# First norm's modulation computed as rows on four column groups, weights loaded ahead of the tokens, root taken per token block

## The diff under test

The silu of the condition, padded with zeros to 32 columns, becomes the stationary operand, and the weights the moving one, 512 columns at a time. The eight 128-row pieces of a weight group go to four groups of 32 array columns, two pieces each, and leave four partial sums in partitions 0, 32, 64, 96 (and one up, for the second condition). They are copied to SBUF, and a matmul against a 0/1 matrix `pick` adds the four and turns the result to columns. All four weight groups have buffers of their own and are loaded ahead of x. Variance, root, reciprocal and scaling are done per token block, each before the evictions of that block, in the programs of ScalarE and VectorE.

```diff
         @block.sync
             for g in range(MOD_FIRST):
-                if g >= WRING:
-                    sp.wait_ge(w_used, g - WRING + 1)
-                sp.dma_start(wmod[:, g % WRING], io["w_mod"][g]).then_inc(w_in[g % WRING], 16)
-                if g < 2:
-                    for t in range(5 * g, 5 * g + 5):
-                        sp.dma_start(x[:, t], io["x"][t * P:(t + 1) * P, :]).then_inc(x_in[t], 16)
+                sp.dma_start(wmod[:, g], io["w_mod"][g]).then_inc(w_in[g], 16)
+            for t in range(TILES):
+                sp.dma_start(x[:, t], io["x"][t * P:(t + 1) * P, :]).then_inc(x_in[t], 16)
...
         @block.scalar
-            for t in range(TILES):
-                act.wait_ge(x_in[t], 16)
-                act.activation(junk[:, :], x[:, t], ACT.Square, accum_out=stat[:, 0, t:t + 1]).then_inc(squares, 1)
-                act.wait_ge(squares, t + 1)
-            act.wait_ge(dve_own, 1)
-            act.activation(stat[:, 2], stat[:, 1], ACT.Sqrt).then_inc(std_set, 1)
-            act.wait_ge(mod_half, 2)
-            for n in range(0, 24, 2):
-                feature_evac(act, c, tp, turned, act_evac, n, 0, c.y)
+            act.wait_ge(pad_set, 1)
+            act.activation(cpad[:, :, 0:2], cc[:, :, :], ACT.Silu).then_inc(cond_wide, 1)
+            for g in range(0, MOD_FIRST, 2):
+                act.wait_ge(summed, g + 1)
+                act.activation(rows[:, g], p_rows[:, 0], ACT.Copy).then_inc(rows_act, 1)
+            for m, tiles in enumerate(tiles_of):
+                for t in tiles:
+                    act.wait_ge(x_in[t], 16)
+                    if t:
+                        act.wait_ge(squares, t)
+                    act.activation(junk[:, :], x[:, t], ACT.Square, accum_out=stat[:, 0, t:t + 1]).then_inc(squares, 1)
+                act.wait_ge(var_set, m + 1)
+                cols = slice(tiles[0], tiles[-1] + 1)
+                act.activation(stat[:, 2, cols], stat[:, 1, cols], ACT.Sqrt).then_inc(std_set, 1)
+                if m == 0:
+                    act.wait_ge(mod_half, 2)
+                for n in range(KD * m, KD * m + KD, 2):
+                    feature_evac(act, c, tp, turned, act_evac, n, 0, c.y)
...
         @block.vector
-            dve.wait_ge(squares, TILES)
-            dve.tensor_scalar(stat[:, 1], stat[:, 0], 1.0 / D, NORM_EPS, ALU.mult, ALU.add).then_inc(dve_own, 1)
-            dve.wait_ge(std_set, 1)
-            dve.reciprocal(stat[:, 1], stat[:, 2]).then_inc(dve_own, 1)
-            dve.wait_ge(dve_own, 2)
-            for t in range(TILES):
-                dve.tensor_scalar(x[:, t], x[:, t], stat[:, 1, t:t + 1], None, ALU.mult).then_inc(x_scaled, 1)
-            dve.wait_ge(w_used, MOD_FIRST)
+            dve.wait_ge(ident_set, 2)
+            dve.tensor_reduce(pick[:, :], c.ident[:, :].rearrange("p (l s) -> p s l", l=LANES)[:, 0:2], AX.X, ALU.add).then_inc(pick_set, 1)
+            for g in range(1, MOD_FIRST, 2):
+                dve.wait_ge(summed, g + 1)
+                dve.tensor_copy(rows[:, g], p_rows[:, 1]).then_inc(rows_dve, 1)
+            dve.wait_ge(gathered, MOD_FIRST)
...          # mod and gain as before
-            for n in range(1, 24, 2):
-                feature_evac(dve, c, tp, turned, dve_evac, n, 0, c.y)
+            for m, tiles in enumerate(tiles_of):
+                cols = slice(tiles[0], tiles[-1] + 1)
+                dve.wait_ge(squares, tiles[-1] + 1)
+                dve.tensor_scalar(stat[:, 1, cols], stat[:, 0, cols], 1.0 / D, NORM_EPS, ALU.mult, ALU.add).then_inc(var_set, 1)
+                dve.wait_ge(std_set, m + 1)
+                dve.reciprocal(stat[:, 1, cols], stat[:, 2, cols]).then_inc(inv_set, 1)
+                dve.wait_ge(inv_set, m + 1)
+                for t in tiles:
+                    dve.tensor_scalar(x[:, t], x[:, t], stat[:, 1, t:t + 1], None, ALU.mult).then_inc(x_scaled, 1)
+                for n in range(KD * m + 1, KD * m + KD, 2):
+                    feature_evac(dve, c, tp, turned, dve_evac, n, 0, c.y)
...
         @block.tensor
+            def modulation_rows(g):
+                pe.wait_ge(w_in[g], 16)
+                if g >= 2:
+                    pe.wait_ge(rows_act if g % 2 == 0 else rows_dve, g // 2)
+                for k in range(KD):
+                    lane = k % LANES
+                    mm = pe.matmul(p_rows[32 * lane:32 * lane + 32, g % 2], cpad[:, k], wmod[:, g, k],
+                                   start=(k < LANES), stop=(k >= KD - LANES))
+                mm.then_inc(summed, 1)
+            def modulation_columns(g):
+                pe.wait_ge(rows_act if g % 2 == 0 else rows_dve, g // 2 + 1)
+                for j in range(4):
+                    mm = pe.matmul(c.pm[:, 4 * g + j, :], rows[:, g, j * P:(j + 1) * P], pick[:, :], start=True, stop=True)
+                mm.then_inc(gathered, 1)
             for g in range(MOD_FIRST):
-                pe.wait_ge(w_in[g % WRING], 16 * (g // WRING + 1))
-                modulation(pe, c, g, wmod[:, g % WRING]).then_inc(w_used, 1)
+                modulation_rows(g)
+                if g >= 1:
+                    modulation_columns(g - 1)
+            modulation_columns(MOD_FIRST - 1)
             for n in range(24):
                 feature_turn(pe, c, x, tp, turned, act_evac, dve_evac, x_scaled, n)
-def modulation(pe, c, g, w):
-    for j in range(4):
-        for k in range(KD):
-            mm = pe.matmul(c.pm[:, 4 * g + j, :], w[:, k, j * P:(j + 1) * P], c.cs[:, k, :], start=(k == 0), stop=(k == KD - 1))
-    return mm
```

More of the change, by code:

```diff
@@ L127, in phase_a @@
         sem = semaphores(nc, ctx)
-        WRING = 3
+        LANES = 4
         x = sb("a_x", [P, TILES, D])
-        wmod = sb("a_wmod", [P, WRING, KD, 512])
+        wmod = sb("a_wmod", [P, MOD_FIRST, KD, 512])
         cc = sb("a_cc", [P, KD, 2])
+        cpad = sb("a_cpad", [P, KD, 32])
+        pick = sb("a_pick", [P, 2])
+        rows = sb("a_rows", [P, MOD_FIRST, 512])
         junk = sb("a_junk", [P, D])
         stat = sb("a_stat", [P, 3, TILES])
+        p_rows = ctx.enter_context(nc.psum_tensor("a_p_rows", [P, 2, 512], F32))
         tp = ctx.enter_context(nc.psum_tensor("a_tp", [P, 4, 512], F32))
-        consts_in, ident_set, cond_silu = sem("a_consts_in"), sem("a_ident_set"), sem("a_cond_silu")
-        w_in = [sem(f"a_w_in{i}") for i in range(WRING)]
+        consts_in, ident_set, cond_silu, cond_wide = sem("a_consts_in"), sem("a_ident_set"), sem("a_cond_silu"), sem("a_cond_wide")
+        pad_set, pick_set = sem("a_pad_set"), sem("a_pick_set")
+        w_in = [sem(f"a_w_in{i}") for i in range(MOD_FIRST)]
         x_in = [sem(f"a_x_in{i}") for i in range(TILES)]
-        w_used, mod_half = sem("a_w_used"), sem("a_mod_half")
+        summed, rows_act, rows_dve, gathered, mod_half = (sem(f"a_{n}") for n in ("summed", "rows_act", "rows_dve", "gathered", "mod_half"))
         next_in = sem("a_next_in")
-        squares, std_set, x_scaled = sem("a_squares"), sem("a_std_set"), sem("a_x_scaled")
-        turned, act_evac, dve_evac, dve_own = sem("a_turned"), sem("a_act_evac"), sem("a_dve_evac"), sem("a_dve_own")
+        squares, var_set, std_set, inv_set, x_scaled = sem("a_squares"), sem("a_var_set"), sem("a_std_set"), sem("a_inv_set"), sem("a_x_scaled")
+        turned, act_evac, dve_evac = sem("a_turned"), sem("a_act_evac"), sem("a_dve_evac")
+        tiles_of = [range(first // P, (first + width) // P) for first, width in BLOCKS]
         block = ctx.enter_context(nc.Block())
@@ L159, in _ @@
         def _(pool):
+            pool.memset(cpad[:, :, :], 0.0).then_inc(pad_set, 1)
             pool.memset(c.ones[:, :], 1.0).then_inc(ident_set, 1)
@@ L189, in _ @@
+            dve.tensor_reduce(pick[:, :], c.ident[:, :].rearrange("p (l s) -> p s l", l=LANES)[:, 0:2], AX.X, ALU.add).then_inc(pick_set, 1)
[3 more added lines that the diff above has]
+            dve.wait_ge(gathered, MOD_FIRST)
+            dve.wait_ge(consts_in, 32)
             dve.tensor_tensor(c.mod[:, 0:16, :], c.pm[:, 0:16, :],
@@ L199, in _ @@
         @block.tensor
         def _(pe):
-            pe.wait_ge(cond_silu, 1)
+            def modulation_rows(g):
[7 more added lines that the diff above has]
+                mm.then_inc(summed, 1)
@@ L203, in _ @@
+            def modulation_columns(g):
[3 more added lines that the diff above has]
+                mm.then_inc(gathered, 1)
+            pe.wait_ge(cond_wide, 1)
+            pe.wait_ge(pick_set, 1)
             for g in range(MOD_FIRST):
-                pe.wait_ge(w_in[g % WRING], 16 * (g // WRING + 1))
@@ L205, in _ @@
-                modulation(pe, c, g, wmod[:, g % WRING]).then_inc(w_used, 1)
-            pe.wait_ge(ident_set, 2)
+                modulation_rows(g)
+                if g >= 1:
+                    modulation_columns(g - 1)
+            modulation_columns(MOD_FIRST - 1)
             for n in range(24):
                 feature_turn(pe, c, x, tp, turned, act_evac, dve_evac, x_scaled, n)
```

(5 more changed lines are left out.)

## The program it belongs to

```
mod_ctx = silu(c_ctx) @ w_mod + b_mod      # w_mod: 1024 x 6144; shift1 and scale1 are its first 2048 columns
mod_lat = silu(c) @ w_mod + b_mod
h = rmsnorm(x, norm1_g) * (1 + scale1) + shift1
...          # h -> input projection -> two scans -> merge -> second norm -> experts -> final norm
```

## The kernel as it stood

| | |
|---|---|
| timed runs | 2333.58 us (2332.47 to 2334.44) |
| span of the profiled execution | 2325.4 us |
| TensorE busy in the span | 2039.4 us (88%) |
| VectorE, ScalarE busy | 989.2 us (43%), 686.3 us (30%) |
| phase A: first modulation matmul | 10.71 us |
| phase A: last eviction ends | 78.06 us |
| phase B: first projection matmul | 85.52 us |

### Profiler output for the unedited kernel

The page is one execution under the profiler, slowest core; times in us unless marked ns, Lnnn a source line. Parts: engine busy times, 40 slices in busy tenths (PEclk is TensorE's granted clock), DMA queues, the critical chain, the costliest instruction groups (busy, mean ns, idle before and its releaser), DMA issues. The chain is left out here.

```text
span 2325.4 us, 57153 instructions
## 1 busy us (share of the span) xinstructions
PE 2039.4 (88%) x24513; PEld 1770.6 (76%) x24513; DVE 989.2 (43%) x2230; ACT 686.3 (30%) x1621; POOL 440.9 (19%) x556
## 2 busy tenths in 40 slices
PE   8899999988747993898989989869898499999986
PEld 8788888868734772898988979768787388888862
DVE  1467455334875334454545545453544300000006
ACT  2301111236646543343433423220222111111113
POOL 0000000004630004444444521112100000000003
PEclk9999999999878986899999989979998599999998
DMA  6133333303313434121112200036321499999967
GB/s 255 55 109 102 118 121 125 117 32 138 101 39 134 156 111 147 51 47 46 40 26 62 47 14 4 19 107 198 115 91 55 184 356 356 354 359 355 356 234 271
DMA packets 114184, 326.04 MB, mean 140 GB/s; under 512 B 18768, under 2 KB 65456, under 8 KB 102704
## 3 DMA queue, kind: packets, MB, share of 16 engines
q1 hardware_dynamic: 81488, 245.83, 29.9%
q0 software_dynamic: 10800, 41.95, 5.1%
q10 hardware_dynamic: 21680, 35.13, 4.4%
HBM read 256.43 MB, written 66.44 MB: 139 GB/s over the span
## 5 line engine op out<-in xcount | busy, mean ns | idle before, releaser
L2746 PEld LDWEIGHTS f_pab<-f_xt,f_w 128*128 128x128 f32 x2240 | 257.1, 193 | 17.4 <-issue 17.4
L2746 PE MATMUL f_pab<-f_xt,f_w 128*128 128x128 f32 x2240 | 257.4, 276 | 0.8 <-ACT f_xt L2776 0.8
L308 PE MATMUL b_ps<-b_h_hi,b_w_lo 128*128 128x512 f32 (+1 forms) x672 | 239.4, 356 | 9.1 <-DVE b_h_lo L382 9.1
L308 PE MATMUL b_ps<-b_h_lo,b_w_hi 128*128 128x512 f32 (+1 forms) x672 | 238.6, 355 | 0.0
L308 PE MATMUL b_ps<-b_h_hi,b_w_hi 128*128 128x512 f32 (+1 forms) x672 | 238.2, 354 | 0.0
L308 PEld LDWEIGHTS b_ps<-b_h_hi,b_w_lo 128*128 128x128 f32 x672 | 127.7, 190 | 27.0 <-issue 8.5
L2002 DVE TENSOR_TENSOR q_zz<-d_two_i,q_pn 128x128 f32<-128x128 f32 x400 | 100.2, 284 | 102.7 <-PE q_pn L1855 101.8
L308 PEld LDWEIGHTS b_ps<-b_h_hi,b_w_hi 128*128 128x128 f32 x672 | 127.6, 190 | 17.7
L308 PEld LDWEIGHTS b_ps<-b_h_lo,b_w_hi 128*128 128x128 f32 x672 | 127.8, 190 | 17.2
L2761 PE MATMUL f_po<-f_w,f_act 128*128 128x512 f32 x280 | 129.0, 603 | 3.8 <-issue 1.0
L2800 DVE TENSOR_TENSOR f_act<-f_act,f_pab 128x256 f32<-128x256 f32 x35 | 14.8, 421 | 257.0 <-ACT f_act L2781 257.0
(11 more groups left out here) (476 smaller groups left out, 4691.1 us busy)
## 6 DMA issues: line engine op xcount, KB each, us to landing
f_w<-in_w SPq DMA_DIRECT2D x35, 2048.0 KB, 10.5
f_w<-in_w SPq DMA_DIRECT2D x35, 1024.0 KB, 10.3
ys_scratch<-f_out ACTq DMA_DIRECT2D x35, 512.0 KB, 9.2
b_wmod<-in_w_mod ACTq DMA_DIRECT2D x16, 1024.0 KB, 6.8
w_first<-in_w_in SPq DMA_DIRECT2D x14, 1024.0 KB, 4.8
sig_scratch<-b_stage POOLq DMA_DIRECT2D x20, 640.0 KB, 3.2
c_bc<-row_scratch SPq DMA_DIRECT2D x20, 512.0 KB, 3.8
su_scratch<-d_stage SPq DMA_DIRECT2D x16, 640.0 KB, 2.9
```

The costliest lines, as they stand in the source:

```text
L308: mm = pe.matmul(ps[j % 2][:, n, 0:width], rounded(wt[:, j // 2, k, (j % 2) * P:(j % 2 + 1) * P]), rounded(ht[:, k, first:first + width]), ...
L2746: mm = pe.matmul(pab[:, b, w, f * P:(f + 1) * P], w13[:, b, w, k, f * P:(f + 1) * P], xt[:, b, k], start=(k == 0), stop=(k == KD - 1))
```

## Timing with the edit

New time over old: 0.995, so faster.

The changed kernel took 2321.84 us (median of 4 runs, 2316.78 to 2325.51) against 2334.01 us before; the ratio is 0.995, with a 95% interval of 0.9934 to 0.9966. It was run ten more times later: all fourteen times together have a mean of 2323.1 us, and fifty times of the kernel before a mean of 2332.3 us, 9.3 us more.

What follows compares the result with a forecast made beforehand. The prediction took TensorE's 54.7 us of modulation matmuls to bound the first norm. With DMA the new limit, it ends at 30 + 7 + 2 x 14.5 = 66 us instead of 78; 11 us gained gives 2322.5 us, range 2316 to 2329.

Steps and rivals of the forecast that it cites:

- What bounds phase A: First norm: TensorE's 256 modulation matmuls, 54.74 us without a gap, set the end; the change takes them away.
- The price of the new matmuls: Modulation on TensorE: a group of eight 512-column matmuls costs 1.8 us, or 3.7 us at halved clock.
- The rival that would have made the kernel slower: Modulation: column groups do not overlap, clock stays halved; 32 matmuls take 59 us, kernel about 2365 us; chance of slower 0.05.
- The loads as the new limit: First norm: DMA at 410 to 440 GB/s lands the four weights near 24 us; modulation ready near 30 us.
- The exposed chain: Each 512-token block: squares, root, reciprocal, scalings, transposes and last eviction, formerly hidden, take 13 to 16 us.
- The end of the sum: End of the first norm: 30 + 7 + 2 x 14.5 = 66 us instead of 78.
- 7 us for the first block: First norm, behind the modulation: the first block takes some 7 us before the two 512-token blocks.
- all later work moves up by as much: Everything behind the first norm starts 12 us earlier, with 11 us taken as the gain.
- one microsecond for the clock in the pauses: Halved clock in each pause: the 12 us gain is taken as 11 us.

Runs made afterwards that it cites:

- the second execution: The changed kernel profiled once more with no edit; 2325.32 us (10 runs), ratio 0.9963 to the kernel before.

## Review

### Why the prediction was right

**What bounds phase A.** The prediction said that the modulation matmuls, 54.7 us on TensorE with everything else waiting behind them, set the end of phase A (the first norm), and that taking them away pays. That holds, and it is the main cause: the eight-matmul groups that took their place need 10.7 us and the gathering matmuls 4.2 us, and the gain, the scale factors for which all evictions wait, is ready at 28.57 instead of 65.89 us. With the weights made the stationary operand again, and nothing else undone, the 54.74 us came back, phase A ended at 101.09 us instead of 63.58 us, and the kernel took 2350.76 us, slower than the 2331.4 us of the kernel before that ran beside it. (The prediction's 256 matmuls are 256 records, two to a matmul; its sum uses only their time, so nothing hangs on that.)

**The price of the new matmuls.** Predicted were 1.8 us for a group of eight (one 512-column group of the weights) at full clock and 3.7 us at half. Measured were 1.92 us at full clock, 3.64 us at half, and 2.96 to 3.48 us where the clock changed within a group. Both levels occur in one execution, and which group gets which differs between executions. The Trainium skill, "TensorE: Matmul & The Clock Gate", Part 1, section "What's actually happening", states that the gate is not tied to the start of the kernel, so that the same kernel warms up at another place each time; two traces of the changed kernel agree: the second group took 1.92 us in one execution and 3.64 us in the other.

**Side by side.** The rival that would have made the kernel slower was that the four column groups do not overlap and the clock stays halved. They do overlap: a group took 7.05 us with all eight pieces on one column group and 1.92 us with two pieces on each of four, 3.7 times less. Without the overlap the clock would not have stayed halved either: it rose within the 15.9 us of the first two groups, and that kernel took 2337.68 us, 0.26% over the kernel before, not the 30 us that the prediction priced for both together. The Trainium skill, "TensorE: Matmul & The Clock Gate", Part 3, section "Measured speedup vs the span model", gives 2.38 times for three column groups; no run here has three, and the 3.7 times of four is a larger part of the number of groups (0.92) than that (0.79).

**The loads as the new limit.** Predicted was, from a load speed of 410 to 440 GB/s (its rows show 441), that the last weights land near 24 us and the gain is ready near 30 us. Measured: 24.33 us, where the last group's releaser is its DMA, and 28.57 us (31.5 us in the second execution). With the x tiles loaded between the weights again the gain was ready only at 43.80 us and the kernel took 2336.02 us, no better than before. With all eight pieces on one column group it was ready at 44.24 us. So the swap, the overlap and the load order are each needed for the whole gain; they do not add up one by one.

**The exposed chain.** Predicted were 13 to 16 us for each 512-token block, since the squares wait in program order behind the evictions of the block before. Measured: from one block's scaling to the next, 40.54 to 54.66 us, 14.1 us. This part of the change is a loss: with one root for all tiles, and the rest kept, phase B (the input projection) started at 67.6 us instead of 71.1 to 73.4 us. That kernel took 2318.63 us against 2325.32 us for the changed kernel beside it; the intervals of the two overlap, so the 3.5 to 5.8 us of the traces are the better size.

**The end of the sum.** Predicted was phase A's end at 66 us, as 30 us to the gain, 7 us for the first block and two times 14.5 us; it was 63.58 us in the first execution (28.6, 6.9 and two times 14.0 us) and 65.85 us in the second, so phase B starts 14.4 and 12.1 us earlier. The step that was too simple is the one behind it, that all later work moves up by as much. The measured gain is 12.2 us in the first medians and 9.3 us in the means of all runs. From the first projection matmul to the end the two profiles of the kernel before have 2239.9 and 2242.4 us and the two of the changed kernel 2250.2 us; those two of before are of executions 3 to 5 us faster than that kernel's mean, so they make the difference look larger than it is on the average. At the same distance into the later work, TensorE ran 82 records in 20 us at a granted clock of 1.00 before and 56 at 0.62 after: behind a stretch with little work (in both, 10 us without a matmul, 20 us earlier) its clock rose later. The prediction took off one microsecond for the clock in the pauses; the later stretch cost some 3 to 5 us. That the time fell so near the forecast is partly luck, since phase A gained more than was forecast; with just the 12 us that were forecast for it and the same loss behind it, the time would have been about 2326 us (an estimate from these numbers), still in the range.

**What stays open.** Why the later phases are slower on the average by some 3 to 5 us. All four kernels in which the operands are swapped show it: the later stretch is 2250.2 us in the changed kernel (twice) and 2247.4 us with one root, and, though their phase B starts as late as before, 2250.7 us with x between the weights and 2246.7 us with one column group; the kernel with the old matmuls and phase B at 108.6 us has 2243.9 us. So it seems to go with the new modulation and not with the place in time.

The traces show one place where it arises. For the same matmuls, between 640 and 660 us behind the start of phase B, all five executions with swapped operands take 3.0 to 4.8 us longer than the first profile of the kernel before, and the other two with the old matmuls take the same time within 0.1 us. In those five, a 16 KB packet of the DMA queue that the profile calls instruction runs 641 to 644 us behind the start of B, among stores of ScalarE's results, the slowest of which then lands after 4.3 to 5.2 us; in the three others it runs at 655 to 656 us, behind those stores, which land within 3.4 us. With one root ScalarE waits 2.0 us there for a store, and TensorE behind it 2.7 us. TensorE has 24353 matmul records with swapped operands and 24513 without, so the packets of its code may come at other moments. That this is the connection is not shown: no run moved the code and nothing else. Single runs of either kernel scatter by 12 to 18 us, so part of the difference may be chance.

### What to carry to other kernels

When few vectors meet a large weight matrix, stream the weights and keep the vectors stationary; spread the contraction over the column groups until a weight block is computed faster than it arrives, and then put the weights first in the load queue, since their arrival is the next limit. Work that was hidden behind a slow stage comes to light when the stage goes: look at the program order of the engines that share it, because squares queued behind evictions made two gaps of 8.4 and 8.6 us here, and one root ahead of all evictions started the next phase 3.5 to 5.8 us earlier. A gain at the head of a kernel with pauses further on need not be carried to the end whole (here 9.3 of some 13 us were): compare the stretch behind it in several executions before crediting or blaming the change.

### What the runs showed of the hardware that was not expected

The clock column of the profile showed 1.00 from the first microsecond to the end of phase A (the first norm) in the kernel before, and most of the work there did not run at full clock. Its 256 modulation records took 54.74 us, 214 ns each; in the changed kernel sixteen records of the same form (128x128 stationary, two moving columns) took 1.95 us, 122 ns each, at a clock of 1.00, and 3.58 us, 224 ns each, at 0.50. Also the transposes that followed the old modulation went at 0.86 us for four up to about 71 us and at 0.43 us afterwards, with the column at 1.00 throughout: 20 records in 4 us, and then 48 in 6 us.

```profile
66.00:70.00 4.00, 4.00 (x20) 4.00 (x20) 2.18 (x4) 2.39 (x5) 0.00 (x0) 1.00 0.00 0
72.00:78.00 6.00, 5.21 (x48) 4.97 (x46) 5.61 (x7) 5.03 (x7) 0.00 (x0) 1.00 0.00 0
```

The first change that this trace records is a rise to full clock at 71.4 us, just there. Up to the first recorded change the column says nothing in these traces; the durations do. So the old modulation spent its whole 54.74 us near half clock, with TensorE busy without a gap, and in the kernel with the old matmuls and the new order it did so again. At 122 ns each its 256 records would have taken about 31 us (an estimate), so part of what the swap saved is the clock.

The clock also rose during transposes alone: in the changed kernel it was 0.50 at 45 to 47 us and 0.99 at 47 to 49 us, when TensorE had done nothing but transposes since 43.33 us.

```profile
45.00:47.00 2.00, 2.00 (x11) 2.00 (x10) 0.81 (x1) 1.04 (x2) 0.00 (x0) 0.50 0.00 0
47.00:49.00 2.00, 1.84 (x17) 1.59 (x15) 1.75 (x3) 1.34 (x2) 0.00 (x0) 0.99 0.00 0
```
